# Two transformer blocks in one kernel: a finer order of attention units and output chunks, and memory attention on unscaled queries

### Which function is being tuned?

```python
def memory_cross_attention(h, mem_k, mem_v, wq, qnorm, wo):
    q = rms_norm_2((h @ wq).reshape(bsz, T, MEM_HEADS, MEM_HEAD_DIM), qnorm)
    s = jnp.einsum('bthd,bmhd->bhtm', q, mem_k).astype(jnp.float32) * (MEM_HEAD_DIM ** -0.5)
    p = jax.nn.softmax(s, axis=-1).astype(h.dtype)
    o = jnp.einsum('bhtm,bmhd->bthd', p, mem_v)
    return o.reshape(bsz, T, D_MODEL) @ wo
...
def mixer_sublayer(h, ...):
    proj = h @ w_in
    ...
    o_mla = mla_attention(c_q, c_kv, k_rope_raw, ...)        # 8 heads, keys of 96, values of 64
    o_diff = diff_attention(dq, dk, dv, ...)                 # 4 heads, two softmaxes each, then an RMS norm
    o_fox = forgetting_attention(fq, fk, fv, ff, fox_f_bias) # 4 heads, decay from a running sum
    return concatenate([o_mla, o_diff, o_fox]) @ w_out
...
def swa_sink_attention(h, wqkv, bqkv, qnorm, knorm, sinks, wo, bo):  # 16 heads, 4 of keys, window 128
...
def reference(...):
    x = first_block(...)   # 2 layers: mixer_sublayer, layer_norm, grouped_moe (16 experts), layer_norm
    return second_block(x, ...)   # 2 layers: swiglu, (ssd_pool_mixer | swa_sink_attention), memory attention, swiglu
```

### What does the change do?

In the mixers and in local attention the woven order of unit parts is replaced by a written plan: pairs are (unit, part), and None is one piece of the side generator. The output projections beside attention (and local attention's last query projection) are issued in quarters: two of a chunk's four row blocks for one token tile. The RMS norm of the differential heads moves from the unit's end into the side generator, between the two turns of the key/value projection. The memory attention no longer goes through the unit helpers: queries are transposed unscaled, the gain is applied per partition as the transposes are evicted, the root-mean-square factor enters as the exponential's scale, the probabilities are divided before they are transposed, and the values are produced with the head dimension on partitions, so that no transpose of the output follows. The first four query blocks' transposes move into the query projection.

```diff
+def placed(plan):
+
+    steps, places = [], []
+    for x in plan:
+        if x is None:
+            places.append(len(steps))
+        else:
+            steps.append(x)
+    return steps, places
...
+            if quarters:
+                for tt in range(2):
+                    part((0, 1), [tt])
+                    yield
+                    m = part((2, 3), [tt])
+                    if tt == 0:
+                        if full:
+                            m.then_inc(*c.tick((S, name, "mm", turn, 0)))
+                        yield
+                m.then_inc(*c.tick(("used", i), *([(S, name, "mm", turn, 1)] if full else []), sem="used"))
...
-    def attention_pe(self, t, c, S, units, ready, free, sc, pt, lean=False):
-        for u, p in self.parts(len(units)):
+    def attention_pe(self, t, c, S, units, ready, free, sc, pt, lean=False, order=None):
+        for u, p in order or self.parts(len(units)):
...
+    PLAN = [(0, 0), None, (0, 1), (1, 0), None, (0, 2), (1, 1), None, (0, 3), (1, 2), None, (0, 4), (1, 3), None, (1, 4), None,
+            (2, 0), None, (2, 1), (3, 0), None, (2, 2), (3, 1), None,
+            (2, 3), None, (3, 2), (2, 4), None, (3, 3), (4, 0), None, (4, 1), None, None, (3, 4), (4, 2), (4, 3), None,
+            (4, 4), None, (5, 0), (5, 1), (6, 0), (5, 2), (6, 1), (5, 3), None, (6, 2), (5, 4), (7, 0), None, None, (7, 1),
+            (6, 3), None, (7, 2), (6, 4), None, (7, 3), None, None, (7, 4), None, None]
+    ORDER, BESIDE = placed(PLAN)
+
...
-            yield from self.moving_pe(t, c, S, ukv, 256, 1024, self.turned(S, "kv", 2),
-                                      [[self.turned(S, "kv", 2), (S, uq, "ev", 1, 1)]], pairs=two)
+            yield
+            for i, _ in enumerate(self.moving_pe(t, c, S, ukv, 256, 1024, self.turned(S, "kv", 2),
+                                                 [[self.turned(S, "kv", 2), (S, uq, "ev", 1, 1)]], pairs=two)):
+                yield
+                if i == 0:
+                    yield
+                    yield
...
-            yield from self.moving_pe(t, c, S, wo_b, 512, D, ob, [ob], (self.thi[:, 4 * T:], self.tlo[:, 4 * T:]), pairs=two)
+            yield from self.moving_pe(t, c, S, wo_b, 512, D, ob, [ob], (self.thi[:, 4 * T:], self.tlo[:, 4 * T:]), pairs=two,
+                                      quarters=True)
...
-        for _ in self.moving_pe(t, c, S, wq, D, D, n_lo, [free[0:2], free[2:4]], turned=True):
-            pass
-        for n in range(2):
+
+        def heads(n):
             self.heads_pe(t, c, S, ("h", n), lambda tt, i: q[tt][:, (4 * n + i) * 128:(4 * n + i + 1) * 128], 4, 128,
-                          [(S, "qn", n, tt) for tt in range(2)], (4, 5),
-                          self.heads(S, ("h", 0), 4) if n else n_lo[0:2])
-        hs = self.heads(S, ("h", 1), 4)
-        ready = self.heads(S, ("h", 0), 4) + hs
-        run(self.attention_pe(t, c, S, self.cross_units(), ready,
-                              [[(S, wq, "ev", n, tt) for tt in range(2)] for n in range(2)] + [hs, n_lo[2:4]],
-                              att[0:2], att[2:4]))
-        pt = [(S, "pt", 1, 0), (S, "pt", 1, 1)]
-        self.turn_pe(t, c, S, "o", lambda tt: o[tt], 8, (S, "o", 1), pt + [(S, "o", 1)] * 2)
+                          [(S, wq, "ev", n, tt) for tt in range(2)], (4 + 2 * n, 5 + 2 * n), n_lo[2 * n:2 * n + 2])
+        for i, _ in enumerate(self.moving_pe(t, c, S, wq, D, D, n_lo, [free[0:2], free[2:4]], turned=True)):
+            if i == 2:
+                heads(0)
+        heads(1)
+        for tt in range(2):
+            for h in range(4):
+                for w in c.need([(S, wq, "ev", tt, x) for x in range(2)], self.heads(S, ("h", h // 2), 4)):
+                    t.wait_ge(*w)
+                for n in range(2):
+                    i = 2 * h + n
+                    m = t.matmul(self.bank[PAIRS[tt][h // 2]][:, h % 2 * 256:h % 2 * 256 + 256],
+                                 qT[:, i * T + tt * 128:i * T + tt * 128 + 128], self.memk[:, i * T:(i + 1) * T],
+                                 start=(n == 0), stop=(n == 1))
+            m.then_inc(*c.tick((S, "scores", tt)))
+        for tt in range(2):
+            for n in range(2):
+                for w in c.need((S, "prob", tt, n), self.heads(S, ("h", tt), 4)):
+                    t.wait_ge(*w)
+                for x in range(4):
+                    m = t.transpose(self.bank[4 + 2 * tt + n][:, x * 128:(x + 1) * 128],
+                                    P[tt][:, (4 * n + x) * 128:(4 * n + x + 1) * 128], self.ident)
+                m.then_inc(*c.tick((S, "pT", tt, n)))
+        for tt in range(2):
+            for h in range(4):
+                for w in c.need((S, "pt", tt, h // 2), (S, "pt", h // 2, h % 2)):
+                    t.wait_ge(*w)
+                for d in range(2):
+                    for k in range(2):
+                        m = t.matmul(self.bank[4 + h][:, d * T + tt * 128:d * T + tt * 128 + 128],
+                                     self.memv[k][:, h * 256 + d * 128:h * 256 + d * 128 + 128],
+                                     pt[tt][:, (2 * h + k) * 128:(2 * h + k + 1) * 128], start=(k == 0), stop=(k == 1))
+                m.then_inc(*c.tick((S, "o", "tp", h)))
...
-        def scaled(n):
-            for tt in range(2):
-                self.head_scaled(v, c, S, ("q", n, tt), q[tt][:, n * 512:(n + 1) * 512], 2, 256, self.row("xat", "qn"),
-                                 96 + 8 * n + 32 * tt, (S, "rows"), (S, "qn", n, tt))
+                self.rms_dve(v, c, S, ("q", n, tt), 2, 1, 256 * 1e-6, self.cross_at(n, tt))
+
+        def heads(n):
+            for w in c.need((S, ("h", n), "tp", 1)):
+                v.wait_ge(*w)
+            for i in range(2):
+                v.tensor_scalar(qT[:, (4 * n + 2 + i) * T:(4 * n + 3 + i) * T], self.bank[5 + 2 * n][:, i * T:(i + 1) * T],
+                                self.vec(f"xqn{l}", i), None, ALU.mult).then_inc(*c.tick((S, ("h", n), "ev", 1)))
         for i, _ in enumerate(self.pieces(c, wq, D, D)):
             self.split_dve(v, c)
             if i == 1:
                 norm(0)
             if i == 2:
-                scaled(0)
+                heads(0)
+        heads(1)
         norm(1)
-        self.heads_dve(v, c, S, ("h", 0), 4, 128, qT[:, 0:4 * T], (4, 5))
-        scaled(1)
-        self.heads_dve(v, c, S, ("h", 1), 4, 128, qT[:, 4 * T:8 * T], (4, 5))
-        run(self.attention_dve(v, c, S, self.cross_units(), att[2:4]))
+        for tt in range(2):
+            m, s, b = self.cross_st(tt)
+            for n in range(2):
+                for w in c.need((S, "scores", tt)):
+                    v.wait_ge(*w)
+                v.tensor_reduce(m[:, 2 * n:2 * n + 2], r3(self.bank[PAIRS[tt][n]][:, :], 256), AXX, ALU.max).then_inc(*c.tick())
+            for w in c.need(c.last, [(S, ("q", n, tt), "r") for n in range(2)]):
+                v.wait_ge(*w)
+            r = r3(self.st[:, self.cross_at(0, tt):self.cross_at(0, tt) + 16], 8)[:, :, 2:4]
+            v.scalar_tensor_tensor(r3(b, 2), r3(m, 2), -1.0, r, ALU.mult, ALU.mult).then_inc(*c.tick((S, "bias", tt)))
+        for tt in range(2):
+            m, s, b = self.cross_st(tt)
+            for w in c.need((S, "exp", tt)):
+                v.wait_ge(*w)
+            v.reciprocal(s, s).then_inc(*c.tick())
+            for n in range(2):
+                p = r3(P[tt][:, n * 512:(n + 1) * 512], 256)
+                for w in c.need(c.last if n == 0 else None):
+                    v.wait_ge(*w)
+                v.tensor_tensor(p, p, bc(s[:, 2 * n:2 * n + 2], 2, 256), ALU.mult).then_inc(*c.tick((S, "prob", tt, n)))
+        for tt in range(2):
+            for w in c.need((S, "pT", tt, 1)):
+                v.wait_ge(*w)
+            v.tensor_copy(pt[tt][:, 512:1024], self.bank[5 + 2 * tt][:, :]).then_inc(*c.tick((S, "pt", tt, 1)))
...
-    SWA_BESIDE = (3, 6, 9, 12, 20, 22, 25)
+
+    SWA_PLAN = [(0, 0), (0, 1), (1, 0), (0, 2), (1, 1), None, None, (0, 3), (1, 2), None, (0, 4), (1, 3), None, (1, 4),
+                (2, 0), None, (2, 1), None, (2, 2), (2, 3), None, (2, 4),
+                (3, 0), (3, 1), None, (4, 0), (3, 2), (4, 1), None, None, (3, 3), (4, 2), None, (3, 4), None,
+                (5, 0), (4, 3), (5, 1), None, None, (4, 4), (5, 2), (5, 3), None, (5, 4), None]
+    SWA_ORDER, SWA_BESIDE = placed(SWA_PLAN)
...
-        wq2 = self.moving_pe(t, c, S, "wq2", D, 512, n_lo, [n_lo[2:4]], pairs=two)
-        next(wq2)
+        wq2 = self.moving_pe(t, c, S, "wq2", D, 512, n_lo, [n_lo[2:4]], pairs=two, quarters=True)
+        for _ in range(4):
+            next(wq2)
```

More of the change, by code:

```diff
@@ L121 @@
     "mem": [("kn", 256)],
-    "xat": [("qn", 256)],
 }
@@ L572, in pieces, with moving_pe @@
             turn += k0 + n == kt
-    def moving_pe(self, t, c, S, name, Kd, N, ready, free, src=None, turned=False, pairs=PAIRS, wide=512):
+    def moving_pe(self, t, c, S, name, Kd, N, ready, free, src=None, turned=False, pairs=PAIRS, wide=512, quarters=False):
```

(130 more changed lines are left out.)

26 lines of the change are left out of this document (11 added, 15 removed).

### What did one profiled run look like?

One profiled execution on the slowest core, in us unless ns is written; L12 is line 12 of the kernel. 1 busy time (PEld: TensorE's weight loads), 2 busy tenths in 40 slices (PEclk: granted clock), 3 DMA queues, 4 the chain that ended last, 5 costly groups with the idle time before them and its releaser, 6 DMA issues.

```text
span 2354.6 us, 32253 instructions
## 1 busy us (share of the span) xinstructions
PE 2172.9 (92%) x12158; PEld 1880.8 (80%) x12158; DVE 1528.8 (65%) x2118; ACT 1233.8 (52%) x1950; POOL 69.8 (3%) x76
## 2 busy tenths in 40 slices
PE   7987999979887999989999988899999998888999
PEld 5766888867676778868998977689989997777998
DVE  6456999986548989986555657555555556455554
ACT  4443787854534877754444653444444445344443
POOL 0001000000001000000000001000000001000000
PEclk9997999999897999999999999999999999689999
DMA  6122999983223999964555533245545554133553
GB/s 231 61 76 89 332 363 355 364 308 96 83 88 129 362 330 359 353 241 165 195 189 190 171 115 115 102 143 187 186 166 180 184 190 164 36 110 105 182 186 119
DMA packets 124501, 447.11 MB, mean 190 GB/s; under 512 B 14352, under 2 KB 15760, under 8 KB 123408
## 3 DMA queue, kind: packets, MB, share of 16 engines
q1 hardware_dynamic: 124336, 444.94, 54.3%
HBM read 443.83 MB, written 1.05 MB: 189 GB/s over the span
## 4 chain that ended last, share of the span: by engine, by line
PE 49%; DVE 4%; ACT 1%; issue 1%; POOL 0%; DMA 0%; POOLq 0%; DVEq 0%; SPq 0%; ACTq 0%
PE bank L629 8%; PE bank L630 8%; PE bank L631 8%; PE bank L597 4%; PE bank L599 4%; PE bank L598 4%; PE bank L1035 3%; PE bank L1036 3%; PE bank L1037 3%; PE bank L899 1%; PE bank L2338 1%; PE bank L2471 1%; DVE lo L560 0%; ACT scr L772 0%; DMA scr<-in_alibi 0%
## 5 line engine op out<-in xcount | busy, mean ns | idle before, releaser
L560 DVE TENSOR_TENSOR lo<-stage,hi 128x1024 fp32r<-128x1024 f32 (+1 forms) x834 | 976.3, 1207 | 275.6 <-ACT hi L548 247.8
L548 ACT ACTIVATE hi<-stage 128x1024 fp32r<-128x1024 f32 (+1 forms) x834 | 843.4, 1044 | 289.0 <-PE bank L599 95.9
L629 PE MATMUL bank<-thi,hi 128*128 128x256 f32 x1504 | 428.8, 285 | 5.9 <-DVE tlo L705 3.9
L630 PE MATMUL bank<-tlo,hi 128*128 128x256 f32 x1504 | 427.7, 284 | 0.0
L631 PE MATMUL bank<-thi,lo 128*128 128x256 f32 x1504 | 427.6, 284 | 0.0
L629 PEld LDWEIGHTS bank<-thi,hi 128*128 128x128 f32 x1504 | 290.8, 193 | 9.0 <-issue 7.6
L630 PEld LDWEIGHTS bank<-tlo,hi 128*128 128x128 f32 x1504 | 291.0, 193 | 1.4
L631 PEld LDWEIGHTS bank<-thi,lo 128*128 128x128 f32 x1504 | 290.8, 193 | 0.0
L597 PE MATMUL bank<-hi,thi 128*128 128x512 f32 (+3 forms) x656 | 258.7, 394 | 24.0 <-DVE tlo L700 8.5
L599 PE MATMUL bank<-hi,tlo 128*128 128x512 f32 (+3 forms) x656 | 252.9, 386 | 0.0
L598 PE MATMUL bank<-lo,thi 128*128 128x512 f32 (+3 forms) x656 | 252.7, 385 | 0.0
(11 more groups left out here) (337 smaller groups left out, 2837.7 us busy)
## 6 DMA issues: line engine op xcount, KB each, us to landing
stage<-in_exp SPq DMA_DIRECT2D x384, 512.0 KB, 5.8
stage<-in_ffn SPq DMA_DIRECT2D x264, 512.0 KB, 4.7
stage<-in_wi_a SPq DMA_DIRECT2D x16, 512.0 KB, 7.4
stage<-in_wi_b SPq DMA_DIRECT2D x16, 512.0 KB, 4.5
stage<-in_mem_wkv SPq DMA_DIRECT2D x16, 512.0 KB, 6.2
stage<-in_xwq SPq DMA_DIRECT2D x16, 512.0 KB, 4.7
stage<-in_xwo SPq DMA_DIRECT2D x16, 512.0 KB, 4.7
stage<-in_ssd_xbc SPq DMA_DIRECT2D x12, 512.0 KB, 5.0
```

Source lines behind the costliest of these rows:

```text
L548: a.activation(self.hi[i % NR][:, x:y], self.stage[(2 * i + p) % (2 * NS)][:, :y - x], ACT.Copy).then_inc(*c.tick(("hi", i, p), sem="hi"))
L560: v.tensor_tensor(self.lo[i % NR][:, x:y], self.stage[(2 * i + p) % (2 * NS)][:, :y - x], self.hi[i % NR][:, x:y].bitcast(F32), ALU.subtra ...
L629: t.matmul(out, hi[:, ws], self.thi[:, xs], start=(k == 0), stop=False)
L630: t.matmul(out, hi[:, ws], self.tlo[:, xs], start=False, stop=False)
```

### How fast was the old version?

| what | value |
|---|---|
| median of 3 runs | 2365.58 us |
| profiled execution: time, span | 2356.46 us, 2354.6 us |
| mean granted TensorE clock | 0.951 |
| TensorE busy | 2172.9 us (92%) |
| VectorE busy | 1528.8 us (65%) |
| ScalarE busy | 1233.8 us (52%) |
| first mixer, 40 to 165 us: sum of listed TensorE waits | 16.4 us |
| local attention, 1946 to 2076 us: sum of listed TensorE waits | 15.7 us |
| local attention, 1995 to 2062 us: TensorE busy, clock | 56.02 of 67.00 us, 0.68 |
| first memory attention, 1501 to 1534.5 us: TensorE busy, clock | 23.44 of 33.50 us, 0.85 |
| second memory attention, 2100 to 2133.5 us: TensorE busy, clock | 23.50 of 33.50 us, 0.85 |

### What happened to the run time?

Run time went down by 2.4%.

After the change the kernel takes 2309.4 us (median of 4 runs, 2300.37 to 2321.41); before, 2366.74 us (4 runs). The ratio is 0.9761, with a 95% interval of 0.973 to 0.9792: about 57 us, or 49 to 64, off. The forecast was 2337 us, with 2318 as its lower bound. The profiled execution has a span of 2298.6 us, for 2354.6.

A forecast was written before the change was run, and what follows sets the result against it. TensorE was taken as both the busiest engine and the one that waits. Memory attention 17 us, mixers 10 and local attention 4 sum to about 31 us off; 29 was taken, so 2337 us, between 2318 and 2354.

The forecast's parts named there:

- 4 us for filled waits: Local attention: values wait 6.1 us in all, of which fillers may take 4 us.
- I count nothing: Local attention: no gain was counted for its granted clock of 0.68.
- fill a third of the listed waits: Mixers: output-projection quarters between turn and values fill perhaps a third of the waits, 5 us each, 10 in both.
- a chain of 24 us for 33.3: Memory attention, query projection to output projection: about 24 us plus 1 inside the projection, for 33.3 before.
- 17 us in both instances: Memory attention: 8 to 9 us less, twice, 17 us.
- eviction and transposes: Memory attention chain: eviction and transposes counted at 1.8 us.
- scores at 7.4 us: Memory attention chain: scores at 0.231 us a record, 7.4 us, for 8.84 before.
- softmax and transposes at 6: Memory attention chain: softmax and its transposes, about 6 us.
- values at 8.4: Memory attention chain: values computed already turned, 64 records at 0.13 us, 8.4 us.
- The rival: Mixers and local attention: TensorE waits in program order, adding about 12 us a mixer and 15; 2388 us; slower 0.03.

### Why was the prediction wrong?

The kernel went from 2366.74 to 2309.4 us (ratio 0.9761). The forecast, 2337 us, had the direction right and half of the size. The 56 us that the profiles differ by are made up of 20.1 in local attention, 17.8 in the two mixers and 17.8 in the two memory attentions.

The largest cause is TensorE's clock in local attention, and it is the step that failed. The prediction gave that stage 4 us for filled waits and for its low granted clock (0.68 between 1995 and 2062 us) it said "I count nothing". Measured, the stage went from 130.49 to 110.42 us while its idle time fell by only 2.8 us; TensorE's busy time on as many records (582 and 581) fell from 114.82 to 97.56 us, with the clock at 0.94 for 0.79. Mean levels of 0.79 and 0.94 between half and full speed (1.2 and 2.4 GHz) mean 54.8 and 13.2 us at the half level. With local attention's part of the change alone in the kernel before, the stage took 108.16 us and the kernel 0.9937 of its time. With the same order of units but whole chunks it took 123.43 us at a clock of 0.85, so it is the cutting of the dense chunks into quarters, six matmuls at a time, that holds the clock there. And the old kernel with nothing but 36 useless matmuls added to that stage took 115.32 us in it, at a clock of 0.96. That last run separates the clock from the order of the work. The unchanged stage took 124.51 to 130.79 us at clocks of 0.85 to 0.79 in four profiles, so even against the shortest of these the changed stage gained 14 us, not 4.

What the engine did before the clock fell is in the old order: a whole chunk of dense 512-column matmuls, about 5.5 us, ended at 1994 us, the next began at 2034, and between them stood only transposes, score and value matmuls of 64 to 256 columns and a few mask matmuls. Four lines of TensorE's timeline in the kernel before (start, us, engine, line, operation, count, idle before):

```profile
1994.20 0.39 PE L599 MATMUL bank<-hi,tlo 128*128 128x512 f32 x1
...
1998.06 2.51 PE L899 MATMUL bank<-scr 128*128 128x64 f32 x16 [2.59 <-DVE scr L950]
2000.36 1.92 PE L884 MATMUL bank<-const_sb,scr 128*128 128x128 f32 x8
...
2034.19 0.50 PE L597 MATMUL bank<-hi,thi 128*128 128x512 f32 x1
```

Between 2002 and 2033 us TensorE was busy for 26.21 of 31.00 us, at a granted clock of 0.56:

```profile
2002.00:2033.00 31.00, 26.21 (x138) 22.77 (x138) 10.87 (x26) 8.98 (x34) 0.02 (x1) 0.56 0.00 1
```

In this stage the clock fell at about 1982, 1999, 2013 and 2050.5 us, each time just after a wait, of 2.36, 2.59, 2.12 and 1.59 us. It came back at 2033 in small matmuls that had run without a wait since 2026.6, before the next dense chunk began. So these rows do not lay it to the small size of the matmuls alone. The quarters put dense matmuls in between and also shorten the waits (with local attention's part alone the stage idled 11.8 us, with whole chunks 15.7, and the old stage with the useless matmuls 10.9), and no run separates the two. The Trainium skill (TensorE: Matmul & The Clock Gate, Terms) prices time at a reduced clock at the lost share of it; by that, an estimate from the 54.8 and 13.2 us is 20.8 us. The stage's measured 20.1 us, of which 17.3 are busy time, agree roughly.

The second miss is a size: the mixers. The prediction let the quarters of the output projection fill a third of the listed waits, 5 us a mixer. Measured, idle time fell by 7.1 and 6.8 us and busy time by 3.4 and 0.5, and the mixers' part alone brought the kernel to 0.9924. Of the idle time, the quarters account for 2.5 and 2.4 us; with whole chunks at the same places 4.7 and 4.3 us were still saved (2.7 and 3.1 against the least idle time of unchanged mixers). So the reordered parts and side pieces, which the prediction gave nothing, did at least as much for the waits as the quarters, which had been given all. By length the quarters were worth more, 7.2 and 5.0 us a mixer, as the busy time fell with them too.

The memory attention came out as argued. The forecast was a chain of 24 us for 33.3 between the query projection and the output projection, and 17 us in both instances; the chain took 24.35, and the stages went from 82.01 to 74.13 and from 83.02 to 73.12 us, also with that part alone (74.22 and 73.36). Within it eviction and transposes were put at 1.8 us (1.77 measured), scores at 7.4 us (7.07), softmax and transposes at 6 (6.6 from the scores' end to the first value matmul), values at 8.4 (9.14). The dropped scaling and the missing output transposes are what paid; the values became dearer, 64 records for 32, as priced.

The rival, that the finer order would make TensorE wait for units not ready and end at 2388 us, shows in two places: the probability transposes now wait for exponentials, 4.1 us in local attention, where no such wait was listed, and 4.6 us in the first mixer, for 2.0. Both stages still idle less in all, by 2.8 and 7.1 us.

### What carries over to other kernels?

Where a stage's granted clock is well below 1 although TensorE is busy, price the clock before the waits: between clocks of 0.79 and 0.94 as many records took 114.82 and 97.56 us, 17 us of busy time, while the stage's idle time fell by only 3. Dense matmuls that must run anyway, cut up and spread among the small ones, were the better remedy here (108.16 us). Useless ones shortened this stage too (115.32 us), but the whole kernel's ratio with them, 0.9976 (0.9951 to 1.0001), just reaches no change. And compare stage by stage, in more than one profile, since a stage that nobody touched moved by 6 to 8 us from one profile to the next.

### What did the hardware show that was not expected?

TensorE's mean granted clock was 0.68 over 67 us of the kernel before in which the engine was busy for 56.02 us, and no wait in that stretch was longer than 2.59 us. It fell to its half level right after waits of 1.59 to 2.59 us. Stages of identical code came out at different clocks in different profiles: local attention at 130.49 us (0.79), 130.35 us (0.79) and 124.51 us (0.85), and the first mixer at 169.04 us (0.91) and 176.87 us (0.85), with idle times that differ by less than 2 us. Part of what a change gains in such a stage is therefore how often its clock falls to the half level, and single runs of the kernel before spread over 2344.94 to 2382.01 us. With the changed order the first mixer took 158.47 and 158.48 us in two profiles.
